# The last group of a hybrid attention layer: the output's attention-free half issued at TensorE's waits, and VectorE's norms reordered

**Profile.** One profiled execution on the slowest core, in us unless ns is written; L12 is line 12 of the kernel. 1 busy time (PEld: TensorE's weight loads), 2 busy tenths in 40 slices (PEclk: granted clock), 3 DMA queues, 4 the chain that ended last, 5 costly groups with the idle time before them and its releaser, 6 DMA issues.

```text
span 1317.5 us, 25715 instructions; the slowest of 8 cores (1313.8 to 1317.5 us)
## 1 busy us (share of the span) xinstructions
PE 1279.8 (97%) x7968; PEld 670.5 (51%) x7968; DVE 764.0 (58%) x1424; ACT 794.4 (60%) x1578; POOL 163.2 (12%) x305
## 2 busy tenths in 40 slices
PE   4799999999999999999999999999999999999996
PEld 1454545546545454644645455464554545455463
DVE  1637566473386757457268775737437774754725
ACT  2355656658646465765865566575675556566483
POOL 3020110200203030020111102020020301101000
PEclk9899999999999999999999999999999999999998
DMA  9873223040141304023023232303204140220301
GB/s 173 172 178 98 72 64 105 12 155 4 33 137 33 137 3 136 33 64 105 2 65 105 65 105 56 114 2 97 73 2 119 54 143 23 81 88 1 128 2 65
DMA packets 28643, 102.17 MB, mean 78 GB/s; under 512 B 3552, under 2 KB 3680, under 8 KB 27616
## 3 DMA queue, kind: packets, MB, share of 16 engines
q1 hardware_dynamic: 22464, 77.64, 16.9%
q0 software_dynamic: 6048, 22.87, 10.2%
HBM read 89.82 MB, written 33.55 MB: 94 GB/s over the span
## 4 chain that ended last, share of the span: by engine, by line
PE 95%; DMA 2%; DVE 1%; ACT 1%; issue 1%; POOL 0%; DVEq 0%; SPq 0%; ACTq 0%; POOLq 0%
PE pb L359 39%; PE pb L545 17%; PE pb L457 9%; PE pb L504 9%; PE pb L502 9%; PE pb L391 6%; PE pb L385 2%; PE pb L381 2%; DMA w_in_bf<-w_in 1%; DMA w_out_bf<-w_uq 1%; PE pb L525 1%; ACT pT L638 1%; PE pb L348 1%; PE pb L428 0%; PE pb L424 0%
## 5 line engine op out<-in xcount | busy, mean ns | idle before, releaser
L359 PE MATMUL pb<-xT,w_in_bf 128*128 128x512 bf16 x2432 | 558.4, 380 | 18.1 <-DMA xT<-x_tr 15.9
L359 PEld LDWEIGHTS pb<-xT,w_in_bf 128*128 128x128 bf16 x2432 | 234.6, 98 | 285.2 <-issue 21.4
L638 ACT ACTIVATE pT<-pb 128x512 bf16<-128x512 f32 (+1 forms) x576 | 318.7, 573 | 47.2 <-PE pb L504 20.8
L545 PE MATMUL pb<-w_out_bf,yT 128*128 128x512 bf16 x1024 | 228.5, 379 | 0.2 <-DVE yT L868 0.2
L457 PEld LDWEIGHTS pb<-Vaug,pT 128*128 128x128 bf16 x2176 | 167.4, 98 | 111.4 <-issue 6.4
L502 PE MATMUL pb<-qn,Kn 128*128 128x512 bf16 (+3 forms) x640 | 221.7, 347 | 0.0
L457 PE MATMUL pb<-Vaug,pT 128*128 128x129 bf16 x2176 | 217.8, 221 | 1.0 <-POOL pT L331 1.0
L504 PE MATMUL pb<-qr,kdup 128*128 128x512 bf16 (+3 forms) x640 | 215.0, 347 | 0.0
L840 DVE RECIPROCAL rs<-pb 128x2 f32<-128x2 f32 x128 | 21.4, 167 | 299.8 <-PE pb L457 299.2
L335 POOL TENSOR_SCALAR_AFFINE_SELECT pT<-pT 128x128 bf16<-128x128 bf16 x128 | 40.4, 316 | 974.5 <-ACT pT L638 974.3
L545 PEld LDWEIGHTS pb<-w_out_bf,yT 128*128 128x128 bf16 x1024 | 99.0, 98 | 117.4 <-issue 0.3
(11 more groups left out here) (94 smaller groups left out, 1139.7 us busy)
## 6 DMA issues: line engine op xcount, KB each, us to landing
xres<-x SPq DMA_DIRECT2D x64, 512.0 KB, 7.6
out<-xres SPq DMA_DIRECT2D x63, 512.0 KB, 3.1
xT<-x_tr POOLq DMA_DIRECT2D x32, 512.0 KB, 8.1
scrX<-positions SPq DMA_DIRECT2D x16, 256.0 KB, 8.0
xres<-w_ut SPq DMA_DIRECT2D x2, 1024.0 KB, 19.1
w_in_bf<-w_in POOLq DMA_DIRECT2D x2, 1024.0 KB, 14.1
w_out_bf<-w_out POOLq DMA_DIRECT2D x1, 2048.0 KB, 38.0
w_out_bf<-w_uq SPq DMA_DIRECT2D x1, 1536.0 KB, 13.8
```

Source lines behind the costliest of these rows:

```text
L359: m = pe.matmul(banks[bank][:], lhsT=w_in_bf[:, ORDER[i], kc, :], rhs=xT[:, n % 2, kc, :], start=(kc == 0), stop=(kc == 7))
L545: m = pe.matmul(banks[RING[k]][:], lhsT=yT[:, c, tt * 128:(tt + 1) * 128], rhs=w_out_bf[:, c, half * 512:(half + 1) * 512], start=(c == 0) ...
L638: act.activation(out=pT[:, step % 4, c0:TG], in_=banks[s % 4][:, c0:TG], func=AF.Exp, scale=SCALE).then_inc(a_exp, 1)
```

**Starting point.**

| what | before |
|---|---|
| time, median of 3 runs | 1320.07 us (lowest 1318.56 us) |
| time of the profiled execution | 1318.57 us |
| its span on the slowest core | 1317.5 us (cores: 1313.8 to 1317.5 us) |
| TensorE busy | 1279.8 us, 97% |
| VectorE busy | 764.0 us, 58% |
| ScalarE busy | 794.4 us, 60% |
| TensorE's last matmul ends | about 1307.3 us into the span |
| last store issued | 1315.49 us |

**Reference program.**

```python
D_MODEL, BATCH, SEQ = 1024, 32, 2048        # MLA_WIDTH = POOL_WIDTH = 512
h = x @ w_in
x_q, x_kv, k_rope_raw, gate_a, u_pool, gate_b = jnp.split(h, splits, axis=-1)
y_a = mla_branch(x_q, x_kv, k_rope_raw, positions, ...) * jax.nn.silu(gate_a)
y_b = pool_branch(u_pool, pool_w, pool_scale) * jax.nn.silu(gate_b)
mix = jnp.concatenate([y_a, y_b], axis=-1) @ w_out
x = layer_norm(alpha * x + mix, ln_g[layer], ln_b[layer])

def layer_norm(x, g, b):
    mu = jnp.mean(x, axis=-1, keepdims=True)
    var = jnp.mean(jnp.square(x - mu), axis=-1, keepdims=True)
    return (x - mu) * lax.rsqrt(var + LN_EPS) * g + b
```

**Modification.** In the last group the four chunks of pooling (4 to 7) of output pieces 0, 1 and 2 are issued after the last three steps of weighted values, and those of piece 3 after the transposes; then chunks 0 to 3 of pieces 0 to 3 follow, and pieces 4 to 7 whole, pooling first. The banks are taken from `LAST_RING`, and the wait for each piece's gated attention is for its own tile alone. VectorE's order is rewritten; tile 3's mean-and-weight step is one instruction of 1024 columns that reads the mean, writes to another buffer (`lifted`, laid over the keys), and no longer waits for ScalarE's root. The stores of the last group are written out apart, with the same pieces.

```diff
+LAST_RING = (4, 5, 0, 1, 6, 7, 3, 2)
+def out_bank(n, k):
+    return RING[k] if n + 1 < NG else LAST_RING[k]
...
+        lifted = Kn_flat[:, 0:2048].bitcast(F32)
...
+            def out_part(n, k, c0, c1):
+                tt, half = k // 2, k % 2
+                for c in range(c0, c1):
+                    m = pe.matmul(banks[out_bank(n, k)][:], lhsT=yT[:, c, tt * 128:(tt + 1) * 128],
+                                  rhs=w_out_bf[:, c, half * 512:(half + 1) * 512], start=(c == (0 if n + 1 < NG else 4)),
+                                  stop=(c == (7 if n + 1 < NG else 3)))
+                return m
...
                     if n + 1 < NG and s >= 4 * nst - 2:
                         early_chunk(n + 1, s - 4 * nst + 2)
+                    if n == NG - 1 and s >= 4 * nst:
+                        k = s - 4 * nst
+                        if k == 0:
+                            pe.wait_ge(v_yTb, 4 * n + 4)
+                        if k < 2:
+                            pe.wait_ge(v_on, 8 * n + 5 + k)
+                        out_part(n, k, 4, 8)
...
-                pe.wait_ge(v_yTb, 4 * n + 4)
+                if n + 1 < NG:
+                    pe.wait_ge(v_yTb, 4 * n + 4)
+                else:
+                    out_part(n, 3, 4, 8)
                 for k in range(8):
-                    pe.wait_ge(v_yTa, 4 * n + (2, 3, 3, 4, 4, 4, 4, 4)[k])
+                    pe.wait_ge(v_yTa, 4 * n + ((2, 3, 3, 4, 4, 4, 4, 4) if n + 1 < NG else (1, 1, 2, 2, 4, 4, 4, 4))[k])
...
+                    if n + 1 < NG:
+                        m = out_part(n, k, 0, 8)
+                    else:
+                        if k > 3:
+                            out_part(n, k, 4, 8)
+                        m = out_part(n, k, 0, 4)
                     m.then_inc(p_out, 1)
...
-                        if n == NG - 1:
-                            normalise(n, 1, 1)
-            finish(NG - 1, 2)
-
-            ve.wait_ge(a_ln, 16 * NG)
+
+            n = NG - 1
+            for k in range(4):
+                residual(n, k)
+            normalise(n, 0, 0)
+            residual(n, 4)
+            normalise(n, 0, 1)
+            residual(n, 5)
+            finish(n, 1)
+            residual(n, 6)
+            residual(n, 7)
+            finish(n, 2)
+            ve.wait_ge(a_ln, 16 * n + 13)
+            ve.scalar_tensor_tensor(out=lifted, in0=xres[:, 3, :], scalar=mv[:, 3, 0:1], in1=lng_bc[:], op0=ALU.add,
+                                    op1=ALU.mult).then_inc(v_fin, 1)
+            ve.wait_ge(v_fin, 8 * n + 7)
+            ve.wait_ge(a_ln, 16 * n + 16)
             for half in range(2):
                 cs = slice(half * 512, (half + 1) * 512)
-                xt = xres[:, 3, cs]
-                ve.scalar_tensor_tensor(out=xt, in0=xt, scalar=mv[:, 3, 0:1], in1=lng_bc[:, cs], op0=ALU.add,
-                                        op1=ALU.mult).then_inc(v_fin, 1)
-                ve.wait_ge(v_fin, 8 * NG - 1 + 2 * half)
-                ve.scalar_tensor_tensor(out=xt, in0=xt, scalar=mv[:, 3, 1:2], in1=lnb_bc[:, cs], op0=ALU.mult,
+                ve.scalar_tensor_tensor(out=xres[:, 3, cs], in0=lifted[:, cs], scalar=mv[:, 3, 1:2], in1=lnb_bc[:, cs], op0=ALU.mult,
                                         op1=ALU.add).then_inc(v_fin, 1)
```

More of the change, by code:

```diff
@@ L275, in sync_program @@
                     sp.dma_start(out=posi, in_=pos_g[n + 1:n + 2, :].broadcast_to([128, TG])).then_inc(d_pos, 16)
-                for tt in range(4):
+                for tt in range(4 if n + 1 < NG else 0):
                     sp.wait_ge(v_fin, 8 * n + 2 * tt + 2)
[L278 to L283, removed]
+                    sp.dma_start(out=out_t[n, tt], in_=xres[:, tt, :]).then_inc(d_store[tt], 16)
+            n = NG - 1
+            for tt in range(3):
+                sp.wait_ge(v_fin, 8 * n + 2 * tt + 2)
+                sp.dma_start(out=out_t[n, tt], in_=xres[:, tt, :]).then_inc(d_store[tt], 16)
+            for half in range(2):
+                cs = slice(half * 512, (half + 1) * 512)
+                sp.wait_ge(v_fin, 8 * n + 8 + half)
+                sp.dma_start(out=out_t[n, 3][:, cs], in_=xres[:, 3, cs]).then_inc(d_store[3], 16)
             for tt in range(4):
@@ L531, in tensor_program @@
                     pe.wait_ge(d_wout, 16)
-                pe.wait_ge(v_yTb, 4 * n + 4)
+                if n + 1 < NG:
+                    pe.wait_ge(v_yTb, 4 * n + 4)
+                else:
+                    out_part(n, 3, 4, 8)
                 for k in range(8):
-                    tt, half = k // 2, k % 2
-                    pe.wait_ge(v_yTa, 4 * n + (2, 3, 3, 4, 4, 4, 4, 4)[k])
+                    pe.wait_ge(v_yTa, 4 * n + ((2, 3, 3, 4, 4, 4, 4, 4) if n + 1 < NG else (1, 1, 2, 2, 4, 4, 4, 4))[k])
                     if n + 1 < NG:
@@ L543, in tensor_program @@
                             pe.wait_ge(a_rms, 6 * (n + 1) + k - 4)
-                    for c in range(8):
-                        m = pe.matmul(banks[RING[k]][:], lhsT=yT[:, c, tt * 128:(tt + 1) * 128],
-                                      rhs=w_out_bf[:, c, half * 512:(half + 1) * 512], start=(c == 0), stop=(c == 7))
+                    if n + 1 < NG:
[4 more added lines that the diff above has]
+                        m = out_part(n, k, 0, 4)
                     m.then_inc(p_out, 1)
@@ L753, in normalise, with residual @@
                                             op1=ALU.add).then_inc(v_fin, 1)
+            def residual(n, k):
+                tt, half = k // 2, k % 2
+                xh = xres[:, tt, half * 512:(half + 1) * 512]
+                if half == 0:
+                    ve.wait_ge(d_xres[tt], 16 * (n + 1))
+                if k == 0 and n > 0:
+                    ve.wait_ge(a_ln, 16 * n)
+                ve.wait_ge(p_out, 8 * n + k + 1)
+                ve.scalar_tensor_tensor(out=xh, in0=xh, scalar=ALPHA, in1=banks[out_bank(n, k)][:], op0=ALU.mult,
+                                        op1=ALU.add, accum_out=sums[:, tt, half:half + 1]).then_inc(v_res, 1)
             def finish(n, tt):
@@ L877, in vector_program @@
                     table(n + 1)
[L879 to L888, removed]
+                for tt in range(4 if n + 1 < NG else 0):
+                    residual(n, 2 * tt)
+                    residual(n, 2 * tt + 1)
                     if tt == 1:
```

**Estimate beforehand.** TensorE bounds the kernel (97% busy), but VectorE alone carries the last group's tail: VectorE ending 2.9 us earlier, less 0.3 us for store crowding, nets 2.6 us of 1318.6 to 1320.1, giving 1316.8 us, range 1314.5 to 1319.5.

**Effect.** The edit hardly moved the run time (-0.22%).

The changed kernel takes 1316.19 us (median of 30 runs) against 1318.96 us for the kernel before (median of 30 runs). The ratio is 0.9978, with a 95% interval of 0.9972 to 0.9984: 2.8 us, a small gain that is clear of the noise. In some executions the cores of one die show a lower granted clock and take longer; every ratio and interval here compares executions without that, and where a trace had it on one die, a core of the other die is read.

What follows compares the result with a forecast made beforehand.

Steps and rivals of the forecast that it cites:

- TensorE ends sooner: Last group: 16 of 64 output matmuls fill TensorE's waits, so it ends near 1305.35 instead of 1307.3 us, 1.9 us earlier.
- The waits that it named: TensorE's idle times in the last group: 0.39 us before the last weighted values, 0.89 before the transposes, 0.18 before the output.
- The delay of the reciprocals: Last group: reciprocals come about 0.35 us later behind the inserted matmuls, but end under them.
- VectorE's chain: Tail of the last group: residual halves end near 1307.15, tile 2 at 1309.75, last half steps near 1312.55; VectorE ends 2.9 us earlier.
- The last tile beside ScalarE: Tile 3's mean-and-weight step (1.28 us) runs beside ScalarE's root until 1311.05 us; ScalarE ends about 1309.65 us.
- The store: Last store follows the one before by 0.75 us instead of 1.5; it landed in 2.0 us before, plus 0.3 for crowding.
- The other side: Inserted matmuls delay weighted values and attention more than they fill, or bank order stalls TensorE: 1321 us; no separate chance given.

Runs made afterwards that it cites:

- TensorE's part alone: The kernel before with only the change's TensorE matmul order; VectorE's order and the last tile's four half steps as before: ratio 0.9989 to the kernel before.
- VectorE's part alone: The kernel before with only VectorE's new order and the last tile's one-piece mean-and-weight step; TensorE's program and banks as before: ratio 0.9991.

**Why the prediction was right, and where it was off.**

The main cause: in the last group VectorE's own queue sets the end, and the change takes idle time out of the head of it. The 16 matmuls that fill TensorE's waits all belong to the first four output pieces, so these pieces reach VectorE 0.86 us apart and not 1.73 us. VectorE waited 4.04 us for other engines after its first residual half and now waits 0.99 us. TensorE's part alone brought VectorE's end 2.11 us forward, VectorE's part alone 1.27 us, both 2.83 us; the time fell from 1318.96 to 1316.19 us. Ends are counted here from the start of the last group's row of eight weighted-values matmuls.

- **The forecast time.** It was 1316.8 us, 0.6 us above the measured one: about 0.4 us because it started from about 1319.4 us and not from 1318.96 us, 0.2 us in the gain (2.6 us against 2.8 us). Its range, 1314.5 to 1319.5 us, would also have held a change that does nothing. What speaks for the mechanism is the steps below.
- **TensorE ends sooner.** The prediction filled TensorE's waits with 16 of the 64 output matmuls and had it end 1.9 us earlier. It ended 2.11 us earlier, at 15.81 us and not 17.92 us. The waits that it named (0.39, 0.89 and 0.18 us) and transposes packed into 0.9 us and not 1.21 us make 1.8 us; it did not say from when it counted the rest. The rows understate what can be filled, since a row lasts to the modelled end of its last matmul and the next row can start before that: after the change a row of four weighted-values matmuls takes 0.39 us (1290.92 us), and the next starts 0.23 us after it (1291.15 us). From start to start, the stretch up to the transposes gave 1.6 us (an estimate, with 12 inserted matmuls at 0.216 us) and the transposes 0.5 us. The delay of the reciprocals was given as 0.35 us and was 0.32 us.
- **VectorE's chain.** The prediction said that the two last residual halves wait behind a norm step, before and after, and had VectorE end 2.9 us sooner; it was 2.83 us. Its reading that this chain sets the end was shown by moving TensorE's end alone: four more matmuls in front of the last output piece put TensorE's last matmul 0.86 us later and VectorE's end 0.00 us later. The same four right after the transposes, ahead of the first piece's attention half, left TensorE's end where the late ones had put it, within 0.01 us, and moved VectorE's by 0.85 us.
- **What was left out.** The prediction was made from ends: it had the last two residual halves end near 1307.15 us without a working for when they start. It named neither the idle time at the head of the tail as what is recovered nor the closer arrival of the first pieces. It had no term for the first norm, which now waits 0.48 us for ScalarE (before, it started without a wait, at 1301.12 us); this is in the 2.83 us. That its 2.9 us comes so close is therefore in part luck.
- **The last tile beside ScalarE.** The prediction let the last tile's mean-and-weight step run beside ScalarE's root. That step of it failed, and by its own times: it had the root end at about 1309.65 us and VectorE come to that tile at 1309.75 us, after it. So it was: the root ended at 1309.53 us (1309.33 us and 0.20 us), and the step began at 1309.80 us. With the four half steps put back, VectorE ended 0.23 us later and waited for no other engine there, so the one large step is worth the cheaper instructions and no overlap. In start times: one step of 1024 columns takes 1.20 us before the next can begin, two of 512 columns 0.67 us each, 0.14 us more; and the half steps wait twice for the step before them (0.18 us each), the one-step form once (0.25 us), 0.11 us more. Together that is 0.25 us, of which 0.23 us show at the end. The Trainium skill, "VectorE: DVE Perf Modes", section "The TRN2 errata — SBUF-src ops pay a fixed extra latency per instruction", says that VectorE pays a fixed cost for each instruction, which one large tile pays once. The trace agrees: 1.28 us for one step of 1024 columns, and 0.74 us for each of two of 512.
- **The store.** The prediction added 0.3 us for two stores 0.75 us apart. From VectorE's end to the span's end it was 2.1 us before and 2.1 us after: that term was mis-sized, and is zero within 0.1 us. With it at zero the predicted gain would be 2.9 us rather than 2.6 us; the measured one is 2.8 us.
- **The other side.** The fear was that the inserted matmuls delay the attention, or that the bank order makes TensorE wait. The first happened (0.32 us), and was more than paid back; of the second there is no sign, as no output row shows idle time.

**What to carry to other kernels.**

In a tail where one engine consumes what another produces, ask which pieces come first, not only when the last one comes: here idle time at the head of the consumer's queue was lost for good (0.85 us of it moved the end by 0.85 us), and slack behind it (1.0 us before the last piece) made the producer's end worth nothing (0.86 us of delay moved the end by 0.00 us). Where the chain of waits shows "issue" between a release and the step it released, look at the timeline of the waiting engine; it may have been busy with something else. Two cures for the same idle time don't add up: TensorE's part alone gave 2.11 us, VectorE's part alone 1.27 us, together 2.83 us.

**What the runs showed of the hardware.**

- On VectorE a step that waits for the step just before it starts later than one that does not. After a 1024-column step the next one that was independent of it started 1.20 us after its start (1308.60 to 1309.80 us), and one that had to wait for its result 1.47 us after (1307.13 to 1308.60 us). With 512 columns it was 0.67 and 0.85 us (1310.84 to 1311.51 us and 1309.99 to 1310.84 us, in the run with the last tile's four half steps put back).
- A release from ScalarE reached VectorE late. In the changed kernel the first norm's wait of 0.48 us is put down to ScalarE's logarithm, though the code waits for the sum of squares in front of it, whose read ended at 1299.17 us (1298.98 us and 0.19 us). The norm started at 1299.64 us, 0.47 us after that; ScalarE's own logarithm, which the code lets wait for the same count, started at 1299.26 us, 0.09 us after it. The wait is 0.47 or 0.48 us on all eight cores. What the difference of 0.38 us is was not tried.
- Four 512-column matmuls added to the last group moved TensorE's end by 0.86 us in front of the last output piece and by 0.87 us right after the transposes, both at a granted clock of 1.00 (the 2.4 GHz level).
